# Seven block products in another order, and four other pieces of work moved

**Trace summary.** The page is one execution under the profiler, slowest core; times in us unless marked ns, Lnnn a source line. Parts: engine busy times, 40 slices in busy tenths (PEclk is TensorE's granted clock), DMA queues, the critical chain, the costliest instruction groups (busy, mean ns, idle before and its releaser), DMA issues.

```text
span 3031.9 us, 45781 instructions
## 1 busy us (share of the span) xinstructions
PE 2886.1 (95%) x16254; PEld 2395.5 (79%) x16254; DVE 1937.6 (64%) x2986; ACT 1428.1 (47%) x2523; POOL 1326.3 (44%) x710
## 2 busy tenths in 40 slices
PE   7999999999998899999997999999989999999998
PEld 4667789988875678989766887898867788788986
DVE  5444958675627548658697438594778863394856
ACT  4555535454456435445555435353543343353634
POOL 3223444444456334444586424444532343244543
PEclk9999999999999999999998999999999999999999
DMA  4112232322220122323213213232322232132322
GB/s 142 47 32 74 91 98 91 112 91 93 95 77 1 50 97 80 109 98 105 88 63 108 90 46 102 96 106 98 105 86 63 68 105 79 53 105 97 105 98 84
DMA packets 77323, 259.58 MB, mean 86 GB/s; under 512 B 9408, under 2 KB 9536, under 8 KB 76736
## 3 DMA queue, kind: packets, MB, share of 16 engines
q1 hardware_dynamic: 74320, 249.42, 25.4%
q10 hardware_dynamic: 2160, 4.86, 0.4%
q0 software_dynamic: 640, 2.62, 0.3%
HBM read 253.71 MB, written 2.10 MB: 84 GB/s over the span
## 4 chain that ended last, share of the span: by engine, by line
PE 63%; DVE 16%; issue 11%; ACT 4%; POOL 4%; DMA 3%; DVEq 0%; POOLq 0%; SPq 0%; ACTq 0%
PE bank L926 9%; PE bank L927 9%; PE bank L928 9%; PE bank L1648 5%; PE bank L1649 5%; PE bank L1650 5%; POOL w_lo L748 3%; DVE t_raw L2477 2%; DVE t_lo L2484 2%; PE bank L1099 1%; PE bank L1098 1%; PE bank L1100 1%; PE bank L1621 1%; PE bank L1620 1%; PE bank L1619 1%
## 5 line engine op out<-in xcount | busy, mean ns | idle before, releaser
L748 POOL TENSOR_TENSOR w_lo<-w_raw,w_hi 128x1024 fp32r<-128x1024 f32 (+2 forms) x273 | 594.5, 2182 | 905.3 <-ACT w_hi L2674 905.2
L2674 ACT ACTIVATE w_hi<-w_raw 128x1024 fp32r<-128x1024 f32 (+2 forms) x427 | 423.0, 992 | 446.4 <-DMA w_raw<-w_pw 52.7
L883 POOL TENSOR_TENSOR w_lo<-w_raw,w_hi 128x512 fp32r<-128x512 f32 x216 | 353.2, 1640 | 433.2 <-DVE t_raw L2477 433.2
L718 POOL TENSOR_TENSOR w_lo<-w_raw,w_hi 128x1024 fp32r<-128x1024 f32 x82 | 200.1, 2443 | 273.7 <-ACT w_hi L2674 273.6
L2484 DVE TENSOR_TENSOR t_lo<-t_raw,t_hi 128x512 fp32r<-128x512 f32 x288 | 250.1, 893 | 6.4
L926 PE MATMUL bank<-xh,w_hi 128*128 128x512 f32 x584 | 235.3, 403 | 0.4
L927 PE MATMUL bank<-xl,w_hi 128*128 128x512 f32 x584 | 231.5, 396 | 0.0
L928 PE MATMUL bank<-xh,w_lo 128*128 128x512 f32 x584 | 231.5, 396 | 0.0
L926 PE MATMUL bank<-hh,w_hi 128*128 128x512 f32 x528 | 210.9, 400 | 4.0 <-POOL w_lo L748 4.0
L927 PE MATMUL bank<-hl,w_hi 128*128 128x512 f32 x528 | 210.6, 399 | 0.0
L928 PE MATMUL bank<-hh,w_lo 128*128 128x512 f32 x528 | 210.2, 398 | 0.0
(11 more groups left out here) (422 smaller groups left out, 8379.8 us busy)
## 6 DMA issues: line engine op xcount, KB each, us to landing
w_raw<-w_ssm_in SPq DMA_DIRECT2D x41, 512.0 KB, 3.5
w_raw<-w_pw SPq DMA_DIRECT2D x24, 512.0 KB, 3.5
w_raw<-w_diff_in SPq DMA_DIRECT2D x24, 512.0 KB, 3.5
w_raw<-w_attn_in SPq DMA_DIRECT2D x18, 512.0 KB, 3.5
w_raw<-w_ffn_in0a SPq DMA_DIRECT2D x16, 512.0 KB, 3.5
w_raw<-w_ffn_in0b SPq DMA_DIRECT2D x16, 512.0 KB, 3.4
w_raw<-w_ssm_out SPq DMA_DIRECT2D x16, 512.0 KB, 3.8
w_raw<-w_ffn_in1a SPq DMA_DIRECT2D x16, 512.0 KB, 3.5
```

Of the source, the lines that this page charges most:

```text
L718: pool.tensor_tensor(w_lo[:, slot, :], w_raw[:, slot, :], w_hi[:, slot, :].bitcast(F32), ALU.subtract).then_inc(w_split, 1)
L748: pool.tensor_tensor(w_lo[:, slot, 0:n], w_raw[:, slot, 0:n], w_hi[:, slot, 0:n].bitcast(F32), ALU.subtract).then_inc(w_split, 1)
L883: ins = pool.tensor_tensor(w_lo[:, s % SLOTS, cs], w_raw[:, s % SLOTS, cs], w_hi[:, s % SLOTS, cs].bitcast(F32), ALU.subtract)
L2674: act.activation(w_hi[:, slot, 0:n], w_raw[:, slot, 0:n], ACT.Copy).then_inc(w_half, 1)
```

**Timings so far.**

| what | before |
|---|---|
| median of 3 runs | 3037.9 us (3033.57 to 3044.76) |
| profiled execution | 3033.74 us, span 3031.9 us |
| busy: TensorE, VectorE, ScalarE, GpSimd | 2886.1, 1937.6, 1428.1, 1326.3 us |
| granted TensorE clock | 0.984 |
| chain that ended last | PE 63%, DVE 16%, issue 11%, ACT 4%, POOL 4%, DMA 3% |
| one rounding of a weight sum (`t_hi`, ScalarE) | 627 ns, 288 of them |
| one weight slab, issue to landing | 3.5 us |

**Reference program.**

```python
# first block: attention, conv_ffn, state-space layer, conv_ffn
# second block: conformer convolution, memory attention, swiglu, differential attention, memory attention, swiglu
def rmsnorm(x, g):
    y = x * lax.rsqrt(jnp.mean(x * x, axis=-1, keepdims=True) + EPS)
    return y * g

def conv_ffn(h, w_in, conv_w, conv_b, w_out):
    gate, up = jnp.split(h @ w_in, [D_FF], axis=-1)          # D_FF = 2816
    gate = causal_dwconv(gate, conv_w, conv_b)               # 3 taps
    return (jax.nn.silu(gate) * up) @ w_out

def swiglu(h, w_gate, w_up, w_down):
    return (jax.nn.silu(h @ w_gate) * (h @ w_up)) @ w_down

def ssm_layer(h, ...):
    ...                                                      # projection, convolution, scan, gate
    yg = yg * lax.rsqrt(jnp.mean(yg * yg, axis=-1, keepdims=True) + EPS)   # 4 groups of 512
    return y @ w_out                                         # 2048 -> 1024
```

**Patch.**

1. The products of a group run in the order 0, 1, 2, 5, 3, 4, 6 instead of 0 to 6, in the program's numbers (P1 Q5 P2 Q4 P6 Q3 P7). The weight sums are rounded in the order 0, 3, 1, 2; the snapshots `p_four` and `p_two` change places.
2. In the last group of a part the snapshot `p_five` goes ahead of the rounding of an output slab.
3. Two conversions of constants go from VectorE to ScalarE and the scaling of the sinks goes to a later slot; TensorE waits for the constants two slots later.
4. A small square root (`warm`) stands at the start of ScalarE's list and at the start of each residual.
5. `ssm_out` runs its first two chunks interleaved: 12 of 16 tiles of each, then the last four of each.

```diff
--- before.py
+++ after.py
@@ -60,7 +60,8 @@
 PARTS = "abc"
 HALF = S // 2
 QUAD = 4
-ORDER = (0, 1, 3, 2)
+ORDER = (0, 3, 1, 2)
+MADE = (0, 1, 2, 3, 5, 4, 6)
 
 
 def feed_forward(kind, layer):
@@ -210,6 +211,7 @@
         ident_b = sb("ident_b", [P, P], BF16)
         masks_b = sb("masks_b", [P, 3, P], BF16)
         eps = sb("eps", [P, 2])
+        warm = sb("warm", [P, 2])
         rstd = sb("rstd", [P, S])
         acc = sb("acc", [P, S])
         sq = sb("sq", [P, 2, S])
@@ -241,8 +243,8 @@
                   for n in range(4)]
         a_mem = [nc.alloc_sbuf_tensor_at(f"a_mem{n}", [P, QUAD, HALF], F32R, offset=m_hi_at + n * QUAD * HALF * 4)
                  for n in range(4)]
-        fac_hi = [a_new[0], a_new[2], a_new[4], a_mem[0], a_mem[2], a_late[0], a_late[2]]
-        fac_lo = [a_new[1], a_new[3], a_new[5], a_mem[1], a_mem[3], a_late[1], a_late[3]]
+        fac_hi = [a_new[0], a_new[2], a_new[4], a_mem[0], a_late[0], a_mem[2], a_late[2]]
+        fac_lo = [a_new[1], a_new[3], a_new[5], a_mem[1], a_late[1], a_mem[3], a_late[3]]
 
 
         cursor[0] = arena
@@ -726,7 +728,7 @@
                     for h in ([c - 11] if 11 <= c < 17 else [6, 7] if c == 17 else []):
                         if h == 0:
                             pool.wait_ge(rel_in, 8 * 16)
-                            pool.wait_ge(cst_ready, 2)
+                            pool.wait_ge(cst_ready, 5)
                         pool.tensor_scalar(rel_t[:, h, :], rel_t[:, h, :], 8.0, None, ALU.mult).then_inc(rel_done, 1)
                         pool.wait_ge(rel_done, 2 * h + 1)
                         pool.tensor_tensor(rel_t[:, h, S:], rel_t[:, h, S:], masks_b[:, 0, :], ALU.add).then_inc(rel_done, 1)
@@ -1060,6 +1062,7 @@
                     feed(EARLY[x])
                     if x == 0:
                         norm_sum()
+                    if x == 2:
                         pe.wait_ge(cst_ready, 5)
                     events(x)
                 for m in range(BM + 2):
@@ -1576,7 +1579,35 @@
                     if k == NT * (NGRP - 2) and squares_left:
                         squares(squares_left.pop())
                     pe.wait_ge(s_yl, k + 1)
-                gemm(ST["ssm_out"], yh, yl, S, low_ready, peel=4)
+                wo = ST["ssm_out"]
+                held = NT * (NGRP - 1)
+
+                def products(c, ks):
+
+                    b = bank[(wo.chunk0 + c) % BANKS][:]
+                    for k in ks:
+                        slot = (wo.slab0 + c * wo.per + k // SLAB) % SLOTS
+                        if c == 0 or k >= held:
+                            low_ready(k)
+                        q = slice(k % SLAB * P, (k % SLAB + 1) * P)
+                        pe.matmul(b, w_hi[:, slot, q], yh[:, k, :], start=(k == 0), stop=False, skip_group_check=True)
+                        pe.matmul(b, w_hi[:, slot, q], yl[:, k, :], start=False, stop=False, skip_group_check=True)
+                        mm = pe.matmul(b, w_lo[:, slot, q], yh[:, k, :], start=False, stop=(k == KI - 1),
+                                       skip_group_check=True)
+                    return mm
+
+                for c in range(2):
+                    pe.wait_ge(bank_free, wo.chunk0 + c + 1)
+                    pe.wait_ge(w_split, SLOTS + wo.slab0 + c * wo.per + 1)
+                    mm = products(c, range(SLAB))
+                    if c == 0:
+                        mm.then_inc(w_used, 1)
+                    pe.wait_ge(w_split, SLOTS + wo.slab0 + c * wo.per + 2)
+                    products(c, range(SLAB, held))
+                products(0, range(held, KI)).then_inc(w_used, 1)
+                products(1, (held,)).then_inc(w_used, 1)
+                products(1, range(held + 1, KI)).then_inc(w_used, 1)
+                gemm(wo, yh, yl, S, None, start=2)
 
             def x_ready(base):
                 return lambda k: pe.wait_ge(x_lo, base + k + 1)
@@ -1642,7 +1673,7 @@
                 def product(n, out, wh, wl, start, stop=True):
 
                     if made and i == 0:
-                        pe.wait_ge(a_low, factors[0] + n + 1)
+                        pe.wait_ge(a_low, factors[0] + MADE.index(n) + 1)
                     for k in range(QUAD):
                         ks = slice(k * P, (k + 1) * P)
                         pe.matmul(out, wh[:, ks], fac_hi[n][:, k, :], start=(start and k == 0), stop=False, skip_group_check=True)
@@ -1667,14 +1698,14 @@
                 if i == 0:
                     pe.wait_ge(bank_free, BANKS + si.chunk0 + 2 * p - 1)
                 pure(2, two_b[:, low], first, 1, True).then_inc(w_used, 1)
+                if g:
+                    pe.wait_ge(k_snap, 4 * g - 1)
+                mixed(5, FOUR_BANK[:, low], 3, True).then_inc(k_prod, 1)
                 pe.wait_ge(k_snap, 4 * g + 1)
                 mixed(3, acc_b[:, low], 1, False).then_inc(k_prod, 1)
                 pe.wait_ge(k_snap, 4 * g + 2)
                 pure(4, mid_b[:, low], second, 1, False).then_inc(w_used, 1)
-                if g:
-                    pe.wait_ge(k_snap, 4 * g)
-                mixed(5, FOUR_BANK[:, low], 3, True).then_inc(k_prod, 1)
-                pe.wait_ge(k_snap, 4 * g + 3)
+                pe.wait_ge(k_snap, 4 * g + 4)
                 mixed(6, acc_b[:, low], 2, False).then_inc(k_prod, 1)
 
             pe.wait_ge(init_done, 5)
@@ -2296,8 +2327,6 @@
             def attn(s):
                 st = ST["attn_in"]
 
-                dve.wait_ge(sink_in, 16)
-                dve.tensor_scalar(sink8[:], sink_c[:], 8.0, None, ALU.mult)
                 norm_recip()
 
                 def evict(c):
@@ -2383,6 +2412,10 @@
 
                 for x in range(SLOT0):
                     events(x)
+                    if x == 2:
+                        dve.wait_ge(cst_ready, 5)
+                        dve.wait_ge(sink_in, 16)
+                        step(dve.tensor_scalar(sink8[:], sink_c[:], 8.0, None, ALU.mult))
                 for m in range(BM + 2):
                     if m < BM:
                         peak(m)
@@ -2450,7 +2483,7 @@
                     dve.tensor_tensor(out, x, y, op).then_inc(a_sum, 1)
 
                 def factor_low(n):
-                    dve.wait_ge(a_high, 7 * a0 + n + 1)
+                    dve.wait_ge(a_high, 7 * a0 + MADE.index(n) + 1)
                     src = [quarter[0, 0], a_first[:], quarter[1, 0], quarter[0, 0], quarter[1, 0],
                            quarter[1, 1], quarter[0, 1]][n]
                     dve.tensor_tensor(fac_lo[n][:], src, fac_hi[n][:].bitcast(F32), ALU.subtract).then_inc(a_low, 1)
@@ -2492,7 +2525,7 @@
 
                 def out_two(g, si, p, i):
                     _, mid_b, _ = group_banks(si, i)
-                    dve.wait_ge(k_snap, 4 * g + 3)
+                    dve.wait_ge(k_snap, 4 * g + 4)
                     dve.wait_ge(w_used, SLOTS + si.slab0 + 2 * p + 2)
                     dve.tensor_tensor(f_u[:, low], mid_b[:, low], p_two[:], ALU.subtract).then_inc(k_out, 1)
 
@@ -2526,7 +2559,7 @@
                                 factor_low(1)
                                 factor_low(2)
                             if p == plain - 1:
-                                factor_low(4)
+                                factor_low(5)
                                 for j in range(1, 4):
                                     weight_low(g0 + plain, j)
                                 break
@@ -2552,7 +2585,7 @@
                             out_last(g - 1, si, e, i - 1)
                         elif plain:
                             plain_up(si, e)
-                            factor_low(5)
+                            factor_low(4)
                             gated(e, si.chunk0 + 2 * p)
                             factor_low(6)
                             lower(e, e)
@@ -2618,12 +2651,9 @@
             if set(stages) & {"attn", "diff", "ssm"}:
 
                 dve.wait_ge(cst_in, 16)
-                dve.tensor_copy(masks_b[:], cst[:, 0:3 * P].rearrange("p (a n) -> p a n", a=3)).then_inc(cst_ready, 1)
                 dve.tensor_copy(pick[:], cst[:, 3 * P:3 * P + 64]).then_inc(cst_ready, 1)
                 dve.tensor_copy(heads[:].rearrange("p (a n) -> p a n", n=64),
                                 ident[0:32, 0:8].unsqueeze(2).broadcast_to([32, 8, 64])).then_inc(cst_ready, 1)
-                dve.tensor_copy(alibi_b[:], cst[:, 3 * P + 64:].rearrange("p (a n) -> p a n", a=8)).then_inc(cst_ready, 1)
-                dve.wait_ge(cst_ready, 5)
             nconv = 0
             for s in stages:
                 if s == "attn":
@@ -2683,6 +2713,7 @@
 
             def residual(st, gain):
                 k0 = KD * nrm[0]
+                act.activation(warm[:], eps[:], ACT.Sqrt)
 
                 def chunk(c, j, i):
 
@@ -3147,6 +3178,10 @@
 
                 next_slab()
                 norm_root()
+                act.wait_ge(cst_in, 16)
```

(30 more changed lines are left out.)

**Estimate beforehand.** TensorE, busy for 95% of the span, was taken to bound the kernel, so only its waits could go. The terms 5.8 + 1.3 + 2.5 + 5 - 4 gave 10.6 us off, some 3027 us, range 3006 to 3046 us.

**Outcome.** Slower: a run takes 0.79% more time than it did.

The changed kernel takes 3058.64 us (median of 5 runs, 3055.46 to 3069.62) against 3035.67 us for the kernel before: a ratio of 1.0079, 95% interval 1.0057 to 1.0101. It is slower by 23 us; 10.6 us less had been forecast, and the time lies above the range. The profiled execution took 3055.96 us, its span 3054.2 us (22.3 us more than before).

The account below looks back on a forecast made before the run.

Parts of the forecast that it names:

- The start: At the kernel's start TensorE no longer waits for constants and the first table load moves under the first DMA: 5.8 us off.
- The state-space output: In the state-space output the second chunk fills part of TensorE's wait for yl: 2.5 us of 4.7 us off.
- The last normalization: Ahead of the last normalization the table load goes too: another 1.3 us off.
- The last groups of the parts: In the parts' last groups the swiglu half of the p_five waits goes, 5 us off; the convolution half gains nothing.
- The price of the order: In the Strassen groups p_two comes about 1.5 us later and slabs are released 1.42 us later: 4 us added for all.
- The strongest way named for a slower time: Late p_two and late slabs stretch all 36 convolution groups by 1 us: 36 us lost, some 3059 us; slower chance 0.14.

**Why the prediction was wrong.**

The main cause of the slower time: in the changed kernel ScalarE takes the snapshot p_two, the copy of the bank that a group's last product adds to, behind a rounding that needs the next group's fourth weight sum, and TensorE's last product waits for it, 48.6 us in all against 9.5 before. Moving the two snapshots p_four and p_two ahead of those roundings, and nothing else, brought the kernel from 1.0079 to 0.9947 of the time before (3018.93 us).

1. The start. The forecast took 5.8 us off for the constants and the first table load. The 150th matmul came 6.3 us earlier. Right.

2. The state-space output. The forecast counted 2.5 us, since the second chunk's second slab is split only after the last yh. It gave 1.9 us, and TensorE waited 3.1 us for that slab's w_lo. Right.

3. The last normalization. The forecast counted 1.3 us for the table load ahead of it. It gave nothing: from the end of the last matmul to the end of the span both kernels take 12.2 us. In the kernel before the load (3017.43 us, 1.28 us long) was already over 1.06 us before the square root, which waited for TensorE. It had never been on the path.

4. The last groups of the parts. The forecast took the 12 waits for p_five to be those of the 12 last groups, and took 5 us off for the swiglu half of them. In the trace of before eight of the 12 stand in last groups and four in the second group of a layer, and the swiglu layers have four of them, 3.1 us in all. With p_five moved as in the change and the old order of products the last groups became 3.2 us shorter, so the gain was there and smaller. In the changed kernel they became 9.1 us shorter (111.4 to 102.3 us), 6.5 us of it in the convolution layers, where nothing had been expected; about as much (102.4 us) is seen with the old order and p_two late, so most of it comes with the late p_two and not with the moved p_five. Why is open.

5. The price of the order. This step failed. The forecast saw that the second rounding needs the fourth sum, that p_two would come about 1.5 us later and that the slabs would be released 1.42 us later. It then named no price for the swiglu layers, argued that in the convolution layers, where VectorE has no gap, the lag would mostly be a phase inside a period that VectorE sets, and put 4 us on all of it. With the order put back and the four other parts of the change kept, the kernel took 3024.16 us and its Strassen groups 734.2 us; in the changed kernel they took 771.3 us. So the price was 37.0 us: 20.1 us in the swiglu layers and 16.9 us in the convolution layers.

VectorE did not keep the period. In the convolution layers of the changed kernel it stood 18.3 us in all ahead of the first sums, against 8.8 us before, as here, where the slab's DMA had been issued at 1278.89 us:

```profile
1282.52 0.69 DVE L2510 TENSOR_TENSOR t_raw<-w_raw 128x512 f32<-128x512 f32 x1 [0.90 <-issue]
```

What the argument missed is that the two delays meet in one chain over two groups. The end of product 4 releases a slab; the slab lands, VectorE makes the sums, ScalarE takes p_two behind the fourth of them, and the last product of the next group waits for p_two. When that product is late, the group behind begins late, its product 4 ends late and releases its slab late, and the chain starts late again. In one swiglu group product 4 ended at 2038.76 us, the slab's DMA was issued at 2038.93 us, the first sum began at 2042.51 us, the fourth ended at 2047.63 us, p_two at 2049.36 us, and the last product began at 2049.41 us after a wait of 0.45 us.

The same chain was harmless in the old order of products, because TensorE has more to do while it runs. In the new order seven products lie between product 4 and the last product of the next group, in the old order eight. In the swiglu layers, median of the 16 groups from the third to the last but one of the second and third parts:

| us from the end of product 4 | end of p_two | start of the last product |
|---|---|---|
| changed | 10.57 | 10.62 |
| changed, the two snapshots ahead of the roundings | 9.09 | 9.74 |
| old order of products, p_two behind the fourth sum | 10.55 | 11.23 |

Seven products take 9.74 us where nothing waits, and eight take 11.23 us; a chain of some 10.6 us fits into the second and not into the first. In the changed kernel the groups of these parts came 10.44 to 10.55 us apart on the mean, where the kernel before needed 9.99 us.

Both halves were tried by themselves. With product 4 moved one place back in the kernel before, so that only the slab is late, the time was 0.9991 of before: no loss on balance. With the old order of products, so that the slab is early, and p_two behind the fourth sum, it was 0.9979, against 0.9953 without that: some 8 us of the 38. By place, in us of the Strassen groups, rounded (the first two rows against the kernel with the order put back, the third against the kernel before):

| | first two groups of a layer | first two of the second and third parts | later groups | last groups | sum |
|---|---|---|---|---|---|
| changed | +9.9 | +11.8 | +21.2 | -5.8 | +37.0 |
| late p_two, early slab | +10.4 | +10.4 | 0.0 | -5.7 | +15.0 |
| late slab alone | +0.1 | +0.5 | +2.9 | -3.3 | +0.2 |

The late p_two alone costs its time at the starts and nothing in the later groups. The 21.2 us of the later groups, 2.9 us of which the late slab costs by itself, need both. No run had exactly the changed product order with an early slab. In the run with p_two late and the slab early p_four stands behind p_two instead of ahead of it, which spares p_two some 0.3 us (an estimate from the 0.27 us between the starts of p_four and the next rounding); that is less than the 0.68 us by which p_two was in time.

The starts were not counted in the forecast at all. In the first group of a layer, behind the chunks made without Strassen, ScalarE and VectorE are full of the layer's factors, the fourth sum comes late, and TensorE waited 5.04 us for p_two in the first swiglu layer where it had waited 1.72 us.

The strongest way named for a slower time was this mechanism, at 36 us and 3059 us, and 3058.64 us was measured. But its 36 us were put on the 36 convolution groups at 1 us each, where 16.9 us were lost, and nothing on the swiglu groups, where 20.1 us were. That the figure came out is luck in part. Slower by over 0.5% was given a chance of 0.14.

**What to carry to other kernels.**

In an engine that works its list in order, a copy that releases another engine's next step belongs ahead of every instruction that waits for something the next round makes; a copy's own duration (0.37 us here) says little, what stands before it in the list says all. When a reorder makes two things later at once, follow the chain once around, over two rounds, and set its length (10.6 us here) beside the work that the waiting engine has in the meantime (9.74 us in the new order, 11.23 us in the old): a lag that either one would absorb alone can close into a loop that sets the period. Look at the first round behind a change of phase by itself, since its slack is not that of the steady state.

**What the runs showed of the hardware.**

The granted TensorE clock of the state-space scan differs from trace to trace with the same work there. The kernel before and then the kernel with the order of products put back and the other parts kept (us; busy times of PE, PEld, DVE, ACT, POOL; granted clock, DMA):

```profile
905.00:1000.00 95.00, 78.34 (x675) 52.42 (x672) 73.09 (x94) 61.16 (x106) 62.53 (x42) 0.95 0.00 1
```

```profile
895.00:1003.00 108.00, 92.70 (x698) 62.05 (x694) 75.45 (x97) 61.62 (x107) 63.07 (x42) 0.82 0.00 1
```

In the second more of the stretch runs at the lower of the two levels (1.2 against 2.4 GHz), and the same 750 matmuls take 121.7 us instead of 111.8 us. Of the six traces two show 121.7 and 121.8 us and four 111.8 to 113.3 us. What TensorE had done before was the same list of matmuls, begun 9.6 us earlier in the second; why the clock fell earlier there is open, and these traces are of different kernels. Executions of one kernel differ too: those of the kernel before with a mean clock of 0.980 over the span took 3040.28 to 3042.12 us, those with 0.984 took 3032.86 to 3036.11 us, in one series of 13. A scan like the second hides or feigns 10 us, which is why the comparisons above use the time of the groups beside the medians.

A table load of ScalarE runs ahead of the wait of the instruction that it serves: the one at 3017.43 us in the kernel before was done while the square root still waited for TensorE. The load at 22.28 us began 0.01 us behind the rounding before it, took 1.28 us, and the square root followed it at 23.58 us. The Trainium skill, "ScalarE: Activation LUTs", section "What ACT_TABLE_LOAD costs", states some 1283 ns for the load and some 1380 ns for a drain. The 1283 ns agree with this trace; 0.01 us ahead of the load and 0.02 us behind it show no drain here.
